# First weight parts of three stages written ahead of the layer norm, in a kernel of eight layers on one core

## The diff under test

The high parts of the first two chunks of the first feed-forward layer are written ahead of the layer norm by ScalarE, and the low parts ahead of it by VectorE. For attention and the second feed-forward layer the high part of the first chunk is written ahead of the norm, that of the second chunk after it; the low parts stay where they were.

```diff
-        def ffn_first_hi(act, m):
-            for n in range(2):
+        def ffn_first_hi(act, m, blocks=(0, 1)):
+            for n in blocks:
                 split_hi(act, ffn_u[m][0][n], 0, gate_up_chunk(ffn_u[m][0], 0, n), n, chunk0[f"ffn{m}"] + n)
...
             pool_scalar(act)
+            ffn_first_hi(act, 0)
             ln_scalar(act, 4)
-            ffn_first_hi(act, 0)
             xT_scalar(act, 5)
             ffn_scalar(act, 0)
+            att_mix.hi(act, 0)
             ln_scalar(act, 5)
-            att_mix.hi(act, 0, 1)
+            att_mix.hi(act, 1)
             xT_scalar(act, 6)
             att_scalar(act, 6)
+            ffn_first_hi(act, 1, (0,))
             ln_scalar(act, 6)
-            ffn_first_hi(act, 1)
+            ffn_first_hi(act, 1, (1,))
             xT_scalar(act, 7)
...
             pool_vector(dve, link)
+            ffn_first_lo(dve, 0)
             ln_vector(dve, link, 4)
-            ffn_first_lo(dve, 0)
             xT_vector(dve, 5)
```

## What the kernel has to compute

```python
def _swiglu(x, w_gate, w_up, w_down):
    return (jax.nn.silu(x @ w_gate) * (x @ w_up)) @ w_down

def second_block(x, ...):
    for i in range(DEPTH):                      # DEPTH = 2
        if i % 2 == 0:
            h = _multiscale_pool(x, pool_w[j], pool_scale[j])
        else:
            h = _diff_attention(x, w_qkv[j], w_o[j], lam_p[j], subln_g[j], rel_table, lambda_init)
        x = _layernorm(ALPHA_2 * x + h, ln_mix_g[i], ln_mix_b[i])
        x = _layernorm(ALPHA_2 * x + _swiglu(x, w_gate[i], w_up[i], w_down[i]), ln_ffn_g[i], ln_ffn_b[i])
    return x
```

## The kernel as it stood

| what | value |
|---|---|
| median of 3 runs | 1822.42 us (1821.82 to 1825.08) |
| profiled execution, its own time | 1822.7 us |
| its span | 1820.9 us |
| TensorE matmul busy | 1419.1 us (78%) |
| VectorE busy | 601.0 us (33%) |
| ScalarE busy | 427.4 us (23%) |
| mean granted TensorE clock | 0.877 of full speed |
| VectorE idle before the first statistics of the pool layer's norm (line 329) | 5.29 us |

### One profiled run, no edit

One profiled execution on the slowest core, in us unless ns is written; L12 is line 12 of the kernel. 1 busy time (PEld: TensorE's weight loads), 2 busy tenths in 40 slices (PEclk: granted clock), 3 DMA queues, 4 the chain that ended last, 5 costly groups with the idle time before them and its releaser, 6 DMA issues.

```text
span 1820.9 us, 21082 instructions
## 1 busy us (share of the span) xinstructions
PE 1419.1 (78%) x8842; PEld 917.6 (50%) x8842; DVE 601.0 (33%) x978; ACT 427.4 (23%) x661; POOL 39.3 (2%) x47
## 2 busy tenths in 40 slices
PE   7998665566665789986755656548999999799997
PEld 6787121121121375661211212115999988589997
DVE  5654000000000266640000000003555555755556
ACT  3442000000000243320000000002444444644443
POOL 3000000000000002100000000000000000000000
PEclk9989888687786789996877878889999999799999
DMA  9736999999999922569999999998455753035560
GB/s 339 222 127 250 424 423 424 424 424 424 424 425 423 384 97 111 208 252 424 423 424 424 423 425 423 425 424 300 141 181 186 256 171 126 24 116 185 177 211 27
DMA packets 146659, 533.47 MB, mean 293 GB/s; under 512 B 9740, under 2 KB 73500, under 8 KB 97308
## 3 DMA queue, kind: packets, MB, share of 16 engines
q1 hardware_dynamic: 143972, 527.07, 73.8%
q10 hardware_dynamic: 1176, 2.18, 0.8%
q0 software_dynamic: 1440, 3.18, 0.6%
HBM read 529.78 MB, written 2.62 MB: 292 GB/s over the span
## 4 chain that ended last, share of the span: by engine, by line
PE 49%; DMA 38%; DVE 6%; SPq 3%; ACT 2%; issue 1%; DVEq 0%; ACTq 0%
PE bank L1607 14%; PE bank L594 11%; DMA ring<-in_moe_w_up 7%; DMA arena<-in_moe_w_up 7%; PE bank L1623 6%; DMA moe_slots<-in_moe_w_up 6%; DMA xT<-in_moe_w_down 4%; DMA ring<-in_moe_w_down 4%; PE bank L1085 4%; DMA moe_slots<-in_moe_w_down 3%; DMA xT<-in_moe_w_up 3%; PE bank L491 3%; PE bank L1124 3%; SPq L1245 2%; SPq L1251 2%; PE bank L312 1%
## 5 line engine op out<-in xcount | busy, mean ns | idle before, releaser
L558 DVE TENSOR_TENSOR w_lo<-ring,w_hi 128x1024 fp32r<-128x1024 f32 x210 | 256.6, 1225 | 275.0 <-ACT w_hi L553 267.7
L553 ACT ACTIVATE w_hi<-ring 128x1024 fp32r<-128x1024 f32 x210 | 221.5, 1059 | 347.0 <-PE bank L1607 152.8
L1085 PE MATMUL bank<-ring,arena 128*32 128x512 f32 x1016 | 217.2, 739 | 100.6 <-DMA ring<-in_moe_w_up 43.6
L1124 PE MATMUL bank<-ring,arena 128*32 128x512 f32 x536 | 149.6, 889 | 85.8 <-DMA moe_slots<-in_moe_w_down 25.2
L1607 PE MATMUL bank<-xT_hi,w_hi 128*128 128x256 f32 x704 | 200.1, 284 | 0.6 <-DVE xT_lo L454 0.5
L1607 PE MATMUL bank<-xT_hi,w_lo 128*128 128x256 f32 x704 | 199.5, 283 | 0.0
L1607 PE MATMUL bank<-xT_lo,w_hi 128*128 128x256 f32 x704 | 199.5, 283 | 0.0
L1218 DVE TENSOR_TENSOR arena<-arena,bank 64x512 f32<-64x512 f32 x32 | 22.1, 691 | 457.3 <-ACT arena L1158 457.3
L1085 PEld LDWEIGHTS bank<-ring,arena 128*32 128x32 f32 x1016 | 47.1, 123 | 225.0 <-issue 207.7
L1607 PEld LDWEIGHTS bank<-xT_hi,w_hi 128*128 128x128 f32 x704 | 135.3, 192 | 1.7 <-issue 1.0
L1607 PEld LDWEIGHTS bank<-xT_lo,w_hi 128*128 128x128 f32 x704 | 135.4, 192 | 0.7
(11 more groups left out here) (272 smaller groups left out, 2252.2 us busy)
## 6 DMA issues: line engine op xcount, KB each, us to landing
ring<-in_moe_w_gate SPq DMA_DIRECT2D x76, 1024.0 KB, 26.4
ring<-in_moe_w_down SPq DMA_DIRECT2D x67, 1024.0 KB, 27.1
ring<-in_moe_w_up SPq DMA_DIRECT2D x51, 1024.0 KB, 26.8
arena<-in_moe_w_up SPq DMA_DIRECT2D x28, 1024.0 KB, 26.8
arena<-in_moe_w_gate SPq DMA_DIRECT2D x28, 1024.0 KB, 26.5
moe_slots<-in_moe_w_up SPq DMA_DIRECT2D x24, 1024.0 KB, 27.2
moe_slots<-in_moe_w_gate SPq DMA_DIRECT2D x24, 1024.0 KB, 26.5
moe_slots<-in_moe_w_down SPq DMA_DIRECT2D x24, 1024.0 KB, 27.0
```

Of the source, the lines that this page charges most:

```text
L553: nc.scalar.activation(dst, raw, ACT.Copy).then_inc(hi_ready, 1)
L558: nc.vector.tensor_tensor(lo, raw, hi.bitcast(F32), ALU.subtract).then_inc(split_ready, 1)
L1085: last = nc.tensor.matmul(ps[B_GU[j % 2]][32 * c:32 * c + 32, :], xin[:, k, j * CAP:(j + 1) * CAP], w, start=(k == 0), stop=(k == KD - 1), ...
L1124: last = nc.tensor.matmul(ps[B_DN[c]][32 * j:32 * j + 32, :], hT[:, j // 2, at:at + CAP], slot(ud[j], 2)[:, f % 2, c * HALF:(c + 1) * HALF ...
```

## A guess before measuring

It took each stage start to be bound by a serial chain with TensorE standing still, and the stages by TensorE afterwards. 1.8 + 0.95 + 0.95 = 3.7 us off 1822.4 gave 1818.7 us, range 1816.7 to 1821.2.

## Timing with the edit

The edit hardly moved the run time (-0.34%).

The changed kernel took 1818.98 us (median of 12 runs, 1812.98 to 1820.30) beside 1824.45 us for the kernel before on the same chips (12 runs, 1821.32 to 1826.85). The ratio is 0.9966, 95% interval 0.9958 to 0.9974: 6.2 us faster, 4.7 to 7.7. The two medians alone differ by 5.5 us.

The account below looks back on a forecast made before the run.

Parts of the forecast that it names:

- Idle engines take the early parts at no cost: Before the first feed-forward layer's norm: ScalarE idle 11.07 us and VectorE 5.29 us, enough for writes of 1.99 and 2.36 us.
- First feed-forward layer: 1.8 us: At this layer's start, all four parts ahead of the norm move the cast's end from 1276.38 to about 1274.55 us.
- The new limit is the transposes: First feed-forward layer: last transpose block starts at 1273.17 us, first pair about 0.35 us later, xT ends near 1274.5.
- Attention and second feed-forward layer: 0.95 us each from the one part that moved: At both starts, ScalarE reaches xT 1.0 us sooner and VectorE's first low part no longer waits 0.95 us.
- The table load at attention, pushed behind the early write: at most 0.1 us: At attention's norm, the 1.28 us load moves to about 1466.8, ending near 1468.1 when the square root is wanted.
- The sum of 3.7 us: Gains at the three stage starts: 1.8 us at the first feed-forward layer, 0.95 at attention, 0.95 at the second.
- a way to lose 5 us: An earlier start could shift a stage's matmuls to a lower granted clock, giving about 1824 us; slower had chance 0.05.
- The time of 1818.7 us: Whole kernel: 1822.4 us before, less 3.7 us; range 1816.7 to 1821.2 us.
- the step that the gain is kept because TensorE bounds the stage afterwards: After all three stage starts: TensorE bounds the stages, so the 3.7 us should be kept in the total.

Follow-up runs that it names:

- the partial kernels: The kernel before with only the first feed-forward layer's change (1823.45 us), only the other two stages' (1819.71 us), or only filler matmuls in TensorE's pauses (1821.10 us).

## Looking back

### Why the kernel became faster, and by more than was predicted

The main cause of the measured 6.2 us (4.7 to 7.7) is that weight parts left the serial stretch between a layer norm and the first matmul of the next stage, in three stages, which is worth 1.6 + 1.0 + 1.0 = 3.6 us; and because TensorE then paused for a shorter time, its clock no longer fell at the two feed-forward layers, which is worth about 2 us more, less 0.3 us that were lost again at attention. Counted from the start of one norm to that of the next, the stages became 2.49 (first feed-forward layer), 0.67 (attention) and 2.10 us (second feed-forward layer) shorter, 5.3 us together. These are means over eight traced executions; the old order is the one with the weight parts behind the norm, the new order the one with parts ahead of it.

- *Idle engines take the early parts at no cost.* Right. ScalarE's two high parts (2.00 us) and VectorE's two low parts (2.35 us) ran ahead of the pool layer's norm, and VectorE still waited 3.02 us for TensorE before its statistics.
- *First feed-forward layer: 1.8 us.* Slightly large. An execution of the old order in which the clock did not fall and one of the new differ by 198.75 - 197.17 = 1.58 us. The new limit is the transposes, as predicted, but xT started 0.48 us after the last block of transposes began, where 0.35 had been put.
- *Attention and second feed-forward layer: 0.95 us each from the one part that moved.* Right. From TensorE's first filler matmul of the norm to the first low part of xT it took 6.91 us and then 5.92 at attention, 6.88 and then 5.84 at the second feed-forward layer: 1.0 us each.
- *The table load at attention, pushed behind the early write: at most 0.1 us.* Right. It ended 0.01 us before the square root started, and from the norm's filler to the reciprocal behind it took 0.28 us instead of 0.26.
- *The sum of 3.7 us.* This step failed: its chains hold (1.6 + 1.0 + 1.0 = 3.6 us), but a term is missing. The clock was named only as a way to lose 5 us; a shorter pause that keeps it up was put at nothing. In the old order TensorE paused 1.71 us behind the transposes, and up to 0.54 more, at the start of each feed-forward layer, and the granted clock then fell to 0.5 of full speed in 3 of 5 executions at the first layer and in 4 of 4 at the second. In the new order the pauses were 0.46 us at the first layer and 0.77 and 0.44 us at the second, and it fell in none of 3 at either. That is worth 195.23 - 193.13 - 1.04 = 1.06 us at the second layer (mean segments of either order, less the 1.04 us by which the layer's first product starts sooner) and, on the mean, 2.49 - 1.58 = 0.9 us at the first.
- *The time of 1818.7 us.* It was met within 0.3 us by luck. The gain was about 2 us larger than the forecast 3.7, and the base was about 2 us too low: three runs of the kernel before gave 1822.42 us, twelve gave 1824.45.

That the second layer's microsecond is the clock, and not the earlier start, is shown by the old order with TensorE kept at work by filler matmuls in the pauses: no work started earlier, the clock stayed up, and the segment fell from 195.23 on the mean to 194.17 us, again 1.06 us. At the first layer no filler was tried; there the price of a fall is read from executions in the same order with one (199.84 to 200.44 us) and without one (198.75 and 198.84 us). That the new order prevents the fall at the first layer is likely and not shown: 3 falls in 5 executions against none in 3 could be chance.

At attention the shorter pause, 2.37 instead of 3.40 us, was not short enough. The clock fell in all three executions of the new order too, as in the four of the old. So the step that the gain is kept because TensorE bounds the stage afterwards held at the feed-forward layers and only in part at attention. Of the 1.0 us won at its start (82.03 us on the mean from the norm's filler to the loop over the heads in the old order, 81.06 in the new), 0.3 us are missing in the mean of the whole segment, because the rest of the stage took 60.9 to 62.5 us: the 32 residual matmuls at its end began at the lower clock and needed 4.4 to 6.0 us, by when the clock came back, where the same 32 took 3.74 us at the pool layer with the clock at its upper level. Long ends came in either order, once in four traces of the old and once in three of the new.

The Trainium skill, in "TensorE: Matmul & The Clock Gate", Part 1 on the HAM clock gate, says that the throttled state is the default, that activity releases it, and that the point of change differs from run to run. The traces agree: the residual matmuls at the end of attention began at 1579.58 us in one execution of the changed kernel and at 1580.69 in another, and the granted clock was 1.00 again from 1582 us on in the first and still 0.50 up to 1585 us in the second.

What stays open: the times of the partial kernels scatter too widely to add up such terms (the old order with filler matmuls gained 4.0 us, 2.0 to 6.2, where its three segments are shorter than the mean of the old order by 0.8 + 0.4 + 1.1 = 2.3 us, and the 0.8 is only that no fall came at the first feed-forward layer, which had no filler). The expert stages ahead of the change differ by up to 2 us from trace to trace (the pool layer's norm begins between 1269.4 and 1271.5 us), and no trace can tell whether any of the 6.2 us beyond 5.3 is more than that scatter.

### What to carry to other kernels

Where a stage begins with a serial chain, move work that depends on nothing in the chain into the idle time ahead of it, on each engine for itself: one 1.0 us write gave 1.0 us. Then count TensorE's pause as well as the chain: the shorter pauses kept the clock at its upper level, which was worth about as much again at the second feed-forward layer. Where the pause cannot be shortened, filler matmuls during it can keep the clock up, if they end before the work is due.

### What the runs showed of the hardware that was not expected

A pause of 1.71 us behind the transposes, with up to 0.54 more behind eight matmuls, was enough for the granted clock to fall to 0.5 in 7 of 9 such starts, though the clock was at its upper level ahead of it (1.00) and TensorE stood still for at most 0.42 us in the norm, and the fall cost 1.0 to 1.6 us. With a pause of 0.46 us, or of 0.77 and 0.44 us, it did not come in 6 starts. At attention it came in all 7 starts, with a pause of 3.40 us or of 2.37, and not in the one where filler matmuls left 0.73 us. Whether a given execution fell at the first feed-forward layer was not fixed by the kernel: of three executions of the kernel before, two fell and one did not.
